# Hybrid recurrent decoder step: the SSD mixer's per-head row of cumulative sums, from a diagonal matrix per head to a selector matmul

## The chip, the cores and the metric

The kernel runs on one Trainium2 chip. Each of its eight cores runs the same program on its own eighth of the batch (one prompt sequence of 2048 tokens with 16 meta tokens, and 16 sample sequences of 4 tokens); no data passes between cores. The time is microseconds of the slowest core on the device. Each core has TensorE (matmul, PE in the profile, PEld its weight loads), VectorE (DVE), ScalarE (ACT), GpSimd (POOL) and SyncE (SP, which issues DMAs only). TensorE writes PSUM (8 banks); the others work from SBUF, and DVE and ACT read PSUM too.

## The reference, cut to what matters

Two layers. Layer 0 is an HGRN2 and GLA mixer with a SwiGLU FFN. Layer 1 is a Mamba-2 SSD mixer with a SwiGLU FFN. The change is in the SSD mixer, in the part inside a chunk:

```
def ssd_scan(x, dt, bm, cm, s0, a_neg):
    ...
    cum = jnp.cumsum(dtc * a_neg.reshape(g, r), axis=2)
    cum_t = jnp.moveaxis(cum, 2, -1)
    diff = cum_t[..., :, None] - cum_t[..., None, :]
    causal = jnp.tril(jnp.ones((c, c), dtype=bool))
    decay_ij = jnp.exp(jnp.where(causal, diff, -jnp.inf))
    xdt = xc * dtc[..., None]
    cb = jnp.einsum('bnigs,bnjgs->bngij', cc, bc)
    y_intra = jnp.einsum('bngrij,bnjgrp->bnigrp', cb[:, :, :, None] * decay_ij, xdt)
    decay_end = jnp.exp(cum[:, :, -1:] - cum)
    u = jnp.einsum('bnjgrp,bnjgs->bngrps', xdt * decay_end[..., None], bc)
    ...
    y_inter = jnp.einsum('bnigs,bngrps->bnigrp', cc, s_start) * jnp.exp(cum)[..., None]
```

There are 32 heads in 4 groups, a head has 64 channels, and a state is 128 wide. For each head a matrix exp(cum[i] - cum[j]) under a causal mask is needed, over a tile of tokens.

## The kernel before

The program runs two passes over the sequence of its core (8 tiles of 128 tokens each), pass 0 with an extra tile MS of 80 rows (64 sample rows and 16 meta rows). In each pass: layer 0's mixer, FFN, layer 1's mixer, FFN. Within a pass the tokens go in groups: MS first, then two groups of four tiles (512 tokens), so the SSD mixer treats 16 tiles of 128 rows and one of 80. Activations are kept transposed (features on partitions); the SSD part works with tokens on partitions.

The order of each engine's work is the order in which the code calls the helpers `mm`, `mm_multi`, `transpose_multi`, `act`, `tt`, `ts`, `stt`, `copy` and `dma`. A small tracker (`Prog.op`) notes who wrote and read each buffer and puts semaphore waits on later instructions; an engine runs its instructions strictly in order. Buffers come from an arena (`Arena`) that reuses the memory of closed scopes, and a buffer placed over an old one waits for the old one's last users. In the profile most work stands at the helper's line: L411 is `mm`, L422 `mm_multi`, L430 `transpose_multi`, L380 `act`, L384 `tt`, L387 `ts`, L391 `stt`, L401 a copy on DVE or POOL, L374 a DMA, L909 the square with a sum.

For each tile the SSD part (line 1091 on) does this:

- `prologue(t)`: dt by Exp and Ln on ACT, a = -dt*A on DVE (`stt`), its running sum over the tile's tokens by two matmuls, a DVE copy of it (cumS, tokens x 32 heads), ln(dt) - cum (ncum), exp(cum), the decays, and xw = x times a weight (a DVE product of 2048 columns). Then the four matmuls C B^T and their copy cbm.
- `middle(t, "pre")`: the part from the state and the state update; four matmuls and four products for yis, then four matmuls and eight DVE operations for ST, with four ACT copies.
- `epiB1(t-1)`: the gate and the norm of the tile before (POOL products, ACT squares, DVE scaling).
- `middle(t, "loop")`: 32 heads in a software pipeline. For head h, `stageA` makes on POOL the diagonal matrix Dg of cum[:, h] (one of four buffers), multiplies it on TensorE by a matrix of ones in float32 (this leaves cum[i] in every row) and adds the causal mask by a bfloat16 matmul. `stageB`, one step later, takes exp with the bias ncum[:, h] on ACT (L) and multiplies by cbm on DVE (M). `stageC`, three steps later, is two matmuls of 64 columns. The PSUM bank of stageA is one of three.
- `epiB2(t-1)`: 16 transposes and two copies of the tile before; `epiA(t)`: four DVE sums.

Behind a group's last tile come the `w_out` matmuls, whose weights are loaded by DMAs on POOL's queue into three buffers `wob`. Ahead of the first group of a pass, line 914 on makes negA and 32 diagonal matrices diagD, half on DVE and half on POOL.

## Time and profile before

| | us |
|---|---|
| median of 3 runs | 4055.06 (4052.79 to 4061.68) |
| the profiled execution's own time | 4056.59 |
| its span (slowest core, core 0) | 4055.0 |
| spans of the eight cores | 4026.6 to 4055.0 |

The page's first two parts are these, and a third line for its costliest POOL group:

```profile
PE 2746.4 (68%) x15525; PEld 1474.9 (36%) x15732; DVE 1536.8 (38%) x3615; ACT 1159.0 (29%) x2443; POOL 828.7 (20%) x1116
...
PEclk7587869985665967877799767868998768867898
...
L387 POOL TENSOR_SCALAR arena<-arena 128x128 f32<-128x128 f32 (+3 forms) x592 | 288.7, 493 | 383.9 <-PE bank L422 256.0
```

The first line gives for each engine its busy time, its share of the span and its number of instructions. The second shows the clock granted to TensorE in 40 equal slices of the span, in tenths of full speed (its two levels are 1.2 and 2.4 GHz, 0.50 and 1.00 in the rows below). The third is a group of instructions: engine and operation, output and input with their shapes, count, then busy time and mean ns of one, then the engine's idle time ahead of them and who ended it. The 544 diagonal matrices of the heads are in that group, with 32 diagD and 16 others.

### The profile page before, as it was taken

To read this page: it belongs to the slowest core of one execution; us is meant where nothing else is said; L and a number is where in the kernel's file an instruction comes from. 1 tells how busy PE (TensorE), PEld (TensorE's weight loads), DVE (VectorE), ACT (ScalarE), POOL (GpSimd) and SP (SyncE) were. 2 spreads that over 40 slices of the span, in tenths; PEclk is the share of its full clock that TensorE was granted. 3 is DMA by queue.
4 is the path that set the end of the run, shared out by engine and by line. 5 is a ranking of instruction groups with operands and counts; after the bars stand their busy time and mean duration, and the time that the engine had idled before them with its cause. 6 is when DMAs were issued, how large, how long until landed. Compare 5 with 4: busy or idle time off the path is not lost.

```text
span 4055.0 us, 55659 instructions; the slowest of 8 cores (4026.6 to 4055.0 us)
## 1 busy us (share of the span) xinstructions
PE 2746.4 (68%) x15525; PEld 1474.9 (36%) x15732; DVE 1536.8 (38%) x3615; ACT 1159.0 (29%) x2443; POOL 828.7 (20%) x1116
## 2 busy tenths in 40 slices
PE   2366658964663866776599546657988657856897
PEld 2122224433442443344244323222433443443343
DVE  0733442133462353435321315353124453363213
ACT  1133331122122343334211223332113442443212
POOL 0301011121121143124211101011112341143111
PEclk7587869985665967877799767868998768867898
DMA  7510106527556504520656251014635106404663
GB/s 158 122 20 5 21 1 84 61 29 109 160 176 75 78 2 42 75 31 2 68 68 64 59 114 21 1 22 57 79 36 85 21 5 81 63 1 42 84 67 78
DMA packets 359211, 239.89 MB, mean 59 GB/s; under 512 B 183027, under 2 KB 331283, under 8 KB 358691
## 3 DMA queue, kind: packets, MB, share of 16 engines
q0 software_dynamic: 336048, 191.27, 34.9%
q1 hardware_dynamic: 20438, 36.02, 3.2%
q10 hardware_dynamic: 2432, 9.05, 0.6%
q8 instruction: 141, 2.31, 0.2%
q14 instruction: 152, 1.25, 0.1%
HBM read 370.70 MB, written 33.79 MB: 100 GB/s over the span
## 4 chain that ended last, share of the span: by engine, by line
PE 55%; DVE 15%; DMA 12%; issue 9%; ACT 7%; POOL 1%; ACTq 0%; DVEq 0%; SPq 0%; POOLq 0%; another core or an unknown queue 0%
PE bank L411 45%; DVE arena L384 8%; PE bank L422 8%; ACT arena L380 6%; DVE arena L391 5%; DMA arena<-w_in 3%; DMA arena<-xp 3%; PE bank L430 3%; DMA arena<-w_out 2%; DVE arena L401 1%; DMA arena<-st_s 1%; POOL arena L384 1%; ACT arena L909 1%; DMA arena<-w_u 1%; DVE arena L641 1%
## 5 line engine op out<-in xcount | busy, mean ns | idle before, releaser
L411 PE MATMUL bank<-arena 128*128 128x512 bf16 (+5 forms) x10921 | 2199.5, 353 | 712.2 <-ACT arena L380 221.3
L411 PEld LDWEIGHTS bank<-arena 128*128 128x128 bf16 (+2 forms) x11128 | 1003.6, 105 | 1832.4 <-issue 994.6
L380 ACT ACTIVATE arena<-bank 128x512 bf16<-128x512 f32 (+9 forms) x741 | 398.6, 541 | 1906.2 <-PE bank L411 1392.6
L422 PE MATMUL bank<-arena 128*128 128x128 f32 (+12 forms) x3240 | 491.7, 295 | 319.5 <-ACT arena L380 128.6
L384 DVE TENSOR_TENSOR arena<-arena 128x128 bf16<-128x128 f32 (+7 forms) x833 | 414.6, 509 | 294.4 <-ACT arena L380 173.4
L422 PEld LDWEIGHTS bank<-arena 128*128 128x128 bf16 (+6 forms) x3240 | 344.3, 163 | 423.9 <-issue 399.5
L380 ACT ACTIVATE arena<-arena 128x512 bf16<-128x512 f32 (+10 forms) x750 | 350.8, 513 | 496.1 <-DVE arena L384 342.5
L401 DVE COPY arena<-bank 128x4 f32<-128x4 f32 (+8 forms) x392 | 156.8, 404 | 869.5 <-PE bank L411 648.5
L384 DVE TENSOR_TENSOR arena<-arena,bank 128x512 bf16<-128x512 f32 (+3 forms) x381 | 233.1, 612 | 553.4 <-PE bank L411 529.3
L380 ACT ACTIVATE arena<-bank,arena 128x128 f32<-128x128 f32 (+7 forms) x782 | 332.0, 432 | 348.9 <-PE bank L411 252.0
L391 DVE SCALAR_TENSOR_TENSOR arena<-arena 128x512 bf16<-128x512 f32 (+5 forms) x405 | 281.4, 735 | 312.5 <-ACT arena L380 291.4
L430 PE MATMUL bank<-arena 128*128 128x128 bf16 (+7 forms) x1364 | 202.1, 303 | 270.4 <-DMA arena<-xp 99.0
L384 POOL TENSOR_TENSOR arena<-arena 128x512 f32<-128x512 f32 (+4 forms) x182 | 227.2, 1272 | 696.4 <-ACT arena L380 365.0
L387 POOL TENSOR_SCALAR arena<-arena 128x128 f32<-128x128 f32 (+3 forms) x592 | 288.7, 493 | 383.9 <-PE bank L422 256.0
L430 PEld LDWEIGHTS bank<-arena 128*128 128x128 bf16 (+7 forms) x1364 | 160.6, 149 | 317.1 <-issue 296.1
L374 POOL DMA_DIRECT2D arena<-w_out x80 | 67.7, 861 | 593.0 <-DVE arena L384 350.8
L374 POOL DMA_DIRECT2D arena<-w_in x71 | 57.7, 820 | 482.9 <-PE bank L411 385.0
L384 DVE TENSOR_TENSOR arena<-bank,arena 128x512 f32<-128x512 f32 (+8 forms) x246 | 140.9, 598 | 36.3 <-PE bank L422 22.3
L401 DVE CAST arena<-bank 128x512 bf16<-128x512 f32 (+5 forms) x121 | 58.4, 483 | 225.8 <-PE bank L411 144.4
L374 POOL DMA_DIRECT2D arena<-w_g x44 | 39.0, 886 | 477.0 <-PE bank L411 449.5
L387 DVE TENSOR_SCALAR arena<-arena 128x128 bf16<-128x128 bf16 (+2 forms) x553 | 112.3, 267 | 34.0 <-ACT arena L380 33.4
L374 POOL DMA_DIRECT2D arena<-w_d x32 | 43.0, 1351 | 329.3 <-PE bank L411 329.3
(25 smaller groups left out, 402.4 us busy)
## 6 DMA issues: line engine op xcount, KB each, us to landing
arena<-w_in POOLq DMA_DIRECT2D x50, 1024.0 KB, 9.5
arena<-w_g POOLq DMA_DIRECT2D x44, 512.0 KB, 7.5
arena<-w_u POOLq DMA_DIRECT2D x44, 512.0 KB, 8.9
arena<-w_d POOLq DMA_DIRECT2D x32, 704.0 KB, 7.9
arena<-w_out POOLq DMA_DIRECT2D x40, 512.0 KB, 8.1
ss<-arena POOLq DMA_DIRECT2D x16, 1024.0 KB, 9.8
arena<-w_in POOLq DMA_DIRECT2D x16, 900.0 KB, 33.7
arena<-w_out POOLq DMA_DIRECT2D x40, 256.0 KB, 8.6
```

The lines of the kernel that those rows point to most:

```text
L374: P.op(eng, lambda e: e.dma_start(out=out, in_=in_), reads=reads, writes=writes, dma=True)
L380: P.op("scalar", lambda e: e.activation(out=out, in_=in_, func=func, scale=scale, bias=bias), reads=reads, writes=writes)
L384: P.op(eng, lambda e: e.tensor_tensor(out=out, in0=in0, in1=in1, op=op), reads=reads, writes=writes)
L387: P.op(eng, lambda e: e.tensor_scalar(out=out, in0=in0, scalar1=s1, scalar2=s2, op0=op0, op1=op1), reads=reads, writes=writes)
L391: P.op("vector", lambda e: e.scalar_tensor_tensor(out=out, in0=in0, scalar=scalar, in1=in1, op0=op0, op1=op1), reads=reads, writes=writes)
L401: P.op(eng, lambda e: e.tensor_copy(out=out, in_=in_), reads=reads, writes=writes)
L411: r = e.matmul(out, lhsT=l, rhs=rh, start=(first and i == 0), stop=(last and i == n - 1), **kw)
L422: r = e.matmul(o, lhsT=l, rhs=rh, start=st, stop=sp, **kw)
L430: r = e.transpose(out=o, in_=i_, identity=idn)
L641: r_ = e.tensor_tensor_scan(out=cum.ap[0:dk, 128 * t_:128 * t_ + 128], data0=onesf[0:dk, 0:128], data1=lf.ap[0:dk, 128 * t_:128 * t_ + 128 ...
L909: P.op("scalar", lambda e: e.activation(out=out, in_=in_, func=func, accum_out=accum_out), reads=reads, writes=writes)
```

## The change

A selector Sel is built once in each pass, by one DVE copy: Sel[k, h, :] is 1 where k = h and 0 elsewhere (32 partitions x 32 x 128). In `prologue`, cumS is transposed on TensorE (one float32 matmul by the identity into 32 rows x 128) and copied by ACT into cumT. In `stageA` the float32 matmul is then Sel[:, h, :] by cumT, which leaves cum[i] of head h in every row as before, with 32 rows of operands instead of 128. The POOL instruction of each head and the buffers Dg are gone. To make room in SBUF for Sel, xw and the sample stage's Bm have one buffer instead of two, and the tile MS, which is alone in its group, one smt and cbm.

```diff
             with A.scope():
                 negA = A.alloc("negA", [128, 32])
                 act(negA.ap[:, :], CV("alog"), AF.Exp, [cv.k()], [negA.k()])
+                Sel = A.alloc("Sel", [32, 32, 128])
+                copy(Sel.ap[0:32, :, :], identf[0:32, 0:32].unsqueeze(2).to_broadcast([32, 32, 128]), [mk.k()], [Sel.k()], eng="vector")
                 diagD = A.alloc("diagD", [128, 32, 128], BF16)
...
-                    smts = [A.alloc("smt", [128, 8, 32]) for _ in range(2)]
-                    xws = [A.alloc("xw", [128, 2048], BF16) for _ in range(2)]
-                    cbms = [A.alloc("cbm", [128, 4, 128], BF16) for _ in range(2)]
+                    NB2 = min(2, ntile)
+                    smts = [A.alloc("smt", [128, 8, 32]) for _ in range(NB2)]
+                    cumTs = [A.alloc("cumT", [32, 128]) for _ in range(NB2)]
+                    xws = [A.alloc("xw", [128, 2048], BF16)] * NB2
+                    cbms = [A.alloc("cbm", [128, 4, 128], BF16) for _ in range(NB2)]
                     yis = A.alloc("yis", [128, 2048])
-                    Dgs = [A.alloc("Dg", [128, 128]) for _ in range(4)]
...
                         copy(cumS, bank[0:R, 0:32], [bk], [smt.k(2)], eng="vector")
+                        cumT = cumTs[t % NB2]
+                        tbank_, tbk_ = PS(pool=(0, 1))
+                        transpose_multi([(tbank_[0:32, 0:R], cumS, identf[0:R, 0:R])], [smt.k(2), mk.k()], [tbk_])
+                        copy(cumT.ap[0:32, 0:R], tbank_[0:32, 0:R], [tbk_], [cumT.k()], eng="scalar")
                         act(ncum, dtS, AF.Ln, [smt.k(0)], [smt.k(3)])
                         tt(ncum, ncum, bank[0:R, 0:32], ALU.subtract, [smt.k(3), bk], [smt.k(3)])
...
                         def stageA(h):
-                            Dg = Dgs[h % 4]
-                            ts(Dg.ap[0:R, 0:R], identf[0:R, 0:R], cumS[:, h:h + 1], 1.0, ALU.mult, ALU.mult, [smt.k(2), mk.k()],
-                               [Dg.k()], eng="gpsimd")
                             rbank, rbk = PS(pool=(1, 2, 3))
-                            mm_multi([(rbank[0:R, 0:R], onesf[0:R, 0:R], Dg.ap[0:R, 0:R], True, False, None),
+                            mm_multi([(rbank[0:R, 0:R], Sel.ap[0:32, h, 0:R], cumT.ap[0:32, 0:R], True, False, None),
                                       (rbank[0:R, 0:R], identb[0:R, 0:R], nmaskb[0:R, 0:R], False, True, None)],
-                                     [Dg.k(), mk.k()] + CBK, [rbk])
+                                     [cumT.k(), Sel.k()] + CBK, [rbk])
                             return rbank, rbk
...
-                Bms = [A.alloc("Bm", [64, 512], BF16) for _ in range(2)]
+                Bms = [A.alloc("Bm", [64, 512], BF16)] * 2
```

On TensorE, at the prologue of a group's first tile of 128 rows; `-` and `+` mark what stands there before and now, L422 with 128x32 are the two sums, 128x128 x4 is C B^T, and 32x128 is the output of the new transpose:

```order
 L411 MATMUL bank<-arena 128x512 x128
 L422 MATMUL bank<-arena 128x32 x2
+L430 MATMUL bank<-arena 32x128
 L422 MATMUL bank<-arena 128x128 x4
 L411 MATMUL bank<-arena 128x512 x8
```

The transpose stands between the sums and C B^T, so C B^T and all that follows on TensorE is now behind the wait for DVE's copy of cumS.

On ScalarE, at the prologue of the tile MS (80 rows; the other 16 tiles have the same pattern with 128x32 and 32x128):

```order
 L380 ACTIVATE arena<-bank,arena 128x16
 L380 ACTIVATE arena<-bank 80x512 x4
-L380 ACTIVATE arena<-arena 80x32 x5
+L380 ACTIVATE arena<-arena 80x32 x2
+L380 ACTIVATE arena<-bank 32x80
+L380 ACTIVATE arena<-arena 80x32 x3
 L380 ACTIVATE arena<-bank 128x256
 L380 ACTIVATE arena<-bank 128x512 x36
```

The copy into cumT stands behind the first two activations (Exp and Ln for dt) and ahead of the Ln of ncum and the exponentials of the cumulative sum.

## Rows read from the trace of the kernel before

**Rows 1.** Busy time by stretch (us and count), PEclk is the granted clock; the head loops.

```profile
1200.00:1216.00 16.00, 15.87 (x146) 15.49 (x144) 6.86 (x29) 9.28 (x29) 9.99 (x25) 0.50 0.01 2
...
1420.00:1425.00 5.00, 5.00 (x31) 4.62 (x32) 2.05 (x8) 2.17 (x7) 1.88 (x5) 0.50 0.01 2
1425.00:1437.00 12.00, 11.81 (x115) 9.80 (x115) 6.82 (x23) 8.35 (x23) 8.02 (x20) 1.00 0.01 3
...
3671.00:3683.00 12.00, 11.57 (x117) 9.66 (x116) 6.74 (x23) 8.47 (x24) 7.49 (x19) 1.00 0.01 2
```

**Rows 2.** Timeline (start, us, engine, what): one head at clock 0.50.

```profile
1466.12 0.88 PE L422 MATMUL bank<-arena 128*128 128x128 f32 x3
...
1466.38 0.38 POOL L387 TENSOR_SCALAR arena<-arena 128x128 f32<-128x128 f32 x1 [0.42 <-PE bank L411]
...
1466.80 0.31 PE L411 MATMUL bank<-arena 128*128 128x64 bf16 x2
...
1466.92 0.88 PE L422 MATMUL bank<-arena 128*128 128x128 f32 x3
```

**Rows 3.** Timeline: four heads at clock 1.00.

```profile
1433.48 0.52 PE L422 MATMUL bank<-arena 128*128 128x128 f32 x3
...
1434.16 1.22 POOL L387 TENSOR_SCALAR arena<-arena 128x128 f32<-128x128 f32 x3 [0.35 <-PE bank L411]
...
1434.20 1.65 ACT L380 ACTIVATE arena<-bank,arena 128x128 f32<-128x128 f32 x4 [0.36 <-PE bank L411]
...
1434.81 1.58 DVE L384 TENSOR_TENSOR arena<-arena 128x128 bf16<-128x128 f32 x4 [0.43 <-ACT arena L380]
...
1435.48 0.52 PE L422 MATMUL bank<-arena 128*128 128x128 f32 x3
```

**Rows 4.** Timeline, PE: first and last stageC of the first and last of 16 loops.

```profile
1420.63 0.31 PE L411 MATMUL bank<-arena 128*128 128x64 bf16 x2
...
1438.25 0.22 PE L411 MATMUL bank<-arena 128*128 128x64 bf16 x2 [0.36 <-DVE arena L384]
...
3666.13 0.27 PE L411 MATMUL bank<-arena 128*128 128x64 bf16 x2 [1.95 <-DVE arena L384]
...
3683.49 0.22 PE L411 MATMUL bank<-arena 128*128 128x64 bf16 x2 [0.29 <-DVE arena L384]
```

**Rows 5.** Timeline, PE: float32 weight loads with 64 and 128 rows, clock 0.50.

```profile
1029.60 6.90 PEld L422 LDWEIGHTS bank<-arena 64*128 64x128 f32 x32 [5.80 <-issue]
...
1043.54 1.57 PEld L430 LDWEIGHTS bank<-arena 128*128 128x128 f32 x8 [7.04 <-issue]
```

**Rows 6.** Timeline: the prologue of two tiles, and the first exponentials of the loop behind.

```profile
1405.82 0.83 PE L422 MATMUL bank<-arena 128*128 128x32 f32 x8 [3.20 <-ACT arena L380]
...
1442.61 0.19 DVE L401 COPY arena<-bank 128x32 f32<-128x32 f32 x1 [1.39 <-PE bank L422]
...
1443.66 2.59 DVE L384 TENSOR_TENSOR arena<-arena 128x32 f32<-128x32 f32 x2 [0.57 <-ACT arena L380]
...
1460.18 0.87 ACT L380 ACTIVATE arena<-bank,arena 128x128 f32<-128x128 f32 x3
```

**Rows 7.** Timeline: transposes behind a loop at clock 1.00, and eight at 0.50.

```profile
1570.63 1.05 PE L430 MATMUL bank<-arena 128*128 128x128 bf16 x16
...
1581.33 1.01 PE L430 MATMUL bank<-arena 128*128 128x128 bf16 x8 [9.65 <-DVE arena L391]
```

**Rows 8.** Groups by form, then timeline: a broadcast copy, and where layer 1 begins.

```profile
L401 DVE COPY arena<-arena 64x2048 f32<-64x2048 f32 x1 | 1.2, 1211 | 0.0
...
931.99 2.79 PE L430 MATMUL bank<-arena 64*128 64x64 f32 x24 [34.72 <-DMA arena<-st_c]
...
3063.27 8.82 PE L411 MATMUL bank<-arena 128*128 128x512 bf16 x32 [12.38 <-DMA arena<-w_in]
```

**Rows 9.** Timeline, POOL: the third w_out load of a group.

```profile
1583.22 1.14 POOL L374 DMA_DIRECT2D arena<-w_out  x1 [2.89 <-DVE arena L391]
```

**Rows 10.** Groups by form: DVE's product M of the heads, all of it.

```profile
L384 DVE TENSOR_TENSOR arena<-arena 128x128 bf16<-128x128 f32 x512 | 149.4, 299 | 145.7 <-PE bank L422 53.9 <-ACT arena L380 44.7 <-PE bank L411 19.1
```

More of the change, by code:

```diff
@@ L922, in layer1_mixer, with layer1_group @@
                     try:
-                        layer1_group(g, negA, diagD)
+                        layer1_group(g, negA, diagD, Sel)
                     except _Cut:
                         pass
-        def layer1_group(g, negA, diagD):
+        def layer1_group(g, negA, diagD, Sel):
             kind, c0, n = g
@@ L1109, in prologue @@
                         l0 = 128 * t
-                        smt, xw, cbm = smts[t % 2], xws[t % 2], cbms[t % 2]
+                        smt, xw, cbm = smts[t % NB2], xws[t % NB2], cbms[t % NB2]
                         dtS, aS, cumS, ncum = smt.ap[0:R, 0, :], smt.ap[0:R, 1, :], smt.ap[0:R, 2, :], smt.ap[0:R, 3, :]
@@ L1141, in middle @@
                         l0 = 128 * t
-                        smt, xw, cbm = smts[t % 2], xws[t % 2], cbms[t % 2]
+                        smt, xw, cbm = smts[t % NB2], xws[t % NB2], cbms[t % NB2]
                         dtS, aS, cumS, ncum = smt.ap[0:R, 0, :], smt.ap[0:R, 1, :], smt.ap[0:R, 2, :], smt.ap[0:R, 3, :]
@@ L1175, in middle @@
                         cutpoint(5)
+                        cumT = cumTs[t % NB2]
                         def stageA(h):
-                            Dg = Dgs[h % 4]
-                            ts(Dg.ap[0:R, 0:R], identf[0:R, 0:R], cumS[:, h:h + 1], 1.0, ALU.mult, ALU.mult, [smt.k(2), mk.k()],
-                               [Dg.k()], eng="gpsimd")
                             rbank, rbk = PS(pool=(1, 2, 3))
-                            mm_multi([(rbank[0:R, 0:R], onesf[0:R, 0:R], Dg.ap[0:R, 0:R], True, False, None),
+                            mm_multi([(rbank[0:R, 0:R], Sel.ap[0:32, h, 0:R], cumT.ap[0:32, 0:R], True, False, None),
                                       (rbank[0:R, 0:R], identb[0:R, 0:R], nmaskb[0:R, 0:R], False, True, None)],
-                                     [Dg.k(), mk.k()] + CBK, [rbk])
+                                     [cumT.k(), Sel.k()] + CBK, [rbk])
                             return rbank, rbk
```

## The prediction

> **What bounds the kernel now.** I read the busy time by stretch first, then the timeline of single heads, then the chain between two loops. The change touches the SSD part of layer 1: 16 tiles of 128 rows and one of 80.
>
> A head loop has two regimes. At the start TensorE is granted 0.50 (1.2 GHz) and is busy 5.00 of 5.00 us; then the clock goes to 1.00 (2.4 GHz) for the rest [rows 1]. At 0.50 a head takes 0.80 us: the float32 group of stageA starts at 1466.12, stageC at 1466.80, the next stageA at 1466.92. POOL's diagonal matrix takes 0.38 and then waits 0.42 for TensorE [rows 2], so here TensorE is the bound and POOL has slack.
>
> At 1.00 a head takes 0.50 us, in fours. StageA starts at 1433.48 and ends at 1434.00, exp starts at 1434.20, the product M at 1434.81, and the stageA four heads later is at 1435.48: 2.00 us for 4 heads [rows 3]. That is a ring: C(h) needs M(h), and A(h+4) stands behind C(h) on TensorE. ACT alone needs 1.65 for four, 0.41 a head. POOL is not in the ring: it starts the matrix for A(h+4) at 1434.16 and needs 0.41, so it is ready at about 1434.57, and that stageA starts at 1435.48, 0.9 us later.
>
> A loop lasts from its first stageC to its last: 1420.63 to 1438.47 is 17.84 us, 3666.13 to 3683.71 is 17.58 [rows 4]. The 16 loops add up to 288.5 us, 18.03 each. That is 0.57 a head over 31 steps after 0.22 for the last: 6 to 8 heads at the low clock, the others at the high one.
>
> Between two loops DVE sets the time: the prologue's chain releases the weight and xw products at 1443.66, ST and yis follow, and the first exponentials of the next loop are at 1460.18 [rows 6], behind ST's copies and the squares on ACT.
>
> **The change part by part.**
>
> *POOL's 544 matrices go.* In both regimes they were ready before TensorE wanted them, so taking them away gives nothing by itself. Could POOL have slowed DVE? DVE's product M takes 299 ns on average over all 512 of the large tiles [rows 10], and 0.395 each in a row of four where ACT's pace of 0.41 sets it [rows 3]. The Trainium skill says on its page "SBUF — State Buffer", section "Who interferes with whom", that a DVE instruction with two SBUF inputs and a GpSimd instruction that reads SBUF block one another for a whole instruction. By that rule M could have stood up to one 0.38 us matrix behind POOL, 512 times, 195 us of DVE time in all. The mean of 299 ns leaves no room for this, so I take zero.
>
> *The float32 matmul has 32 rows instead of 128.* No row has 32. The nearest are 64 rows, 6.90 us for 32 loads with their short matmuls, 0.216 each, and 128 rows, 1.57 for 8, 0.196 each, both at the low clock [rows 5]. Fewer rows are not quicker. So a head at 0.50 keeps 0.80 us. The bounds: if the float32 part cost nothing, the ring would still hold 0.50 a head; above, I see no reason for more than 0.85.
>
> *The granted clock.* This is the term that decides. The 80-row loop keeps TensorE as busy as the others, 15.87 of 16 us, and its clock stays at 0.50 to the end [rows 1]. All 16 loops with 128 rows go to 1.00 after about 5 us of the same kind of work; the first one is in the rows. The two kinds of loop run the same instructions back to back; what differs is how much of the array an operand fills. After the change the float32 matmuls, most of stageA's 0.68 us of a head's 0.80 [rows 2], fill 32 rows. The nearest row is thus the 80-row loop, and the new loop lies beyond it. I take it that the clock stays at 0.50 through all 16 loops. Then a loop is 28 heads at 0.80 and a last four of about 2.2 us, 24.7 us, 16 of them 395 us: **+107 us**. Bounds: 0 if the rise comes as before; 16 x (31 x 0.85 + 0.22) = 425, +137, at the top.
>
> The Trainium skill says otherwise: "TensorE: Matmul & The Clock Gate", section "What's actually happening", has the clock set by how busy the PE has been, with no word of how many rows work. By that rule the new loop, as busy as the old, rises as before and this term is nothing. The 80-row loop, busy 15.87 of 16 us at 0.50, speaks against it. It is the first rival below.
>
> *What follows a loop.* The 16 transposes of the tile before take 1.05 us at 1.00 and 1.01 for eight at 0.50, so about 1.9 for 16 [rows 7]. DVE's copy of them stands ahead of epiA, on the path. 12 tiles have them: 12 x 0.85 = **+10 us** (0 to 12), only if the clock stays low.
>
> *The prologue.* Before, the copy of cumS ends at 1442.80 and the weight product starts at 1443.66 [rows 6]. Now ACT has the cumT copy ahead of its Ln and exponentials, and this needs the transpose, which needs cumS. After the cumS copy: 0.2 until TensorE starts, 0.6 for a float32 transpose (stageA's 0.68 less its bfloat16 pass), 0.2 to ACT, 0.35 for the copy (an exp of 128x128 takes 0.37 to 0.41), 0.3 for Ln, 0.1 to DVE, 0.2 each for its two small operations, which ended 0.30 after the copy before. That is 2.15 less 0.30, some 1.8; part of it overlaps, as neighbours on DVE start 0.1 apart. I take 1.6 us a tile. Behind it DVE's chain up to 1460.18 has no slack, so all shows: 17 x 1.6 = **+27 us**; bounds 1.0 and 2.2, so 17 to 37. The four C B^T matmuls wait too, but their copy is used only in the loop.
>
> *Sel.* The nearest copy, float32 with the same broadcast, is 2048 columns in 1.21 us [rows 8]; 4096 columns are 2.4 us, and there are two. In pass 0 DVE's chain leads to the load of st_c, for which TensorE waits 34.72 us up to 931.99: all of 2.4 shows. In pass 1 TensorE waits for w_in up to 3063.27, which hides the copy in part: 0 to 2.4. **+3 us** (2 to 5).
>
> *Buffers.* Without Dg and with one xw, the second wob buffer lies over y instead of Dg and L. Its load now waits, like the third one, for DVE's scaling of y, which released that one at 1583.22 [rows 9]; by then the second had been issued. Loads take 8 us, so the second w_out block comes about 1 us late in each of 4 groups: **+4 us** (0 to 8). The single xw is written a whole loop after it was last read, and the single Bm was already made behind the store of the sample before on POOL's queue: nothing.
>
> **The sum.** 107 + 10 + 27 + 3 + 4 = 151 us, on the profiled execution's own 4056.6: 4207.6. The median of the runs is 1.5 below that execution, so 4206.
>
> **The rivals.**
>
> *The clock rises as before.* For it: 16 of 16 loops with 128-row operands do it, and two bfloat16 groups of each head keep 128 rows. Against it: the 80-row loop. Then 27 + 3 + 4 = 34 us: 4089.
>
> *The ring holds everything.* The 32-row matmuls turn out so short that a head takes 0.50 at either clock. The loops are 16 x (31 x 0.50 + 0.22) = 251.5, -37 us, against +34: 4052, no change. Against it: the 64-row loads, no quicker than the 128-row ones.
>
> *Faster: TensorE's share falls and the ring with it.* With POOL gone and stageA's float32 part short, its latency in the ring (0.52 of 2.00) shrinks and ACT's pace of 0.41 takes over. Loops of 16 x (31 x 0.41 + 0.22) = 207, -82 us, with +34: 4007. It decides from the point at which a head averages under (288.5 - 34)/16 less 0.22, over 31: 0.51 us, where it is 0.57 now. For it: ACT is at 1.65 of 2.00 in the ring; against it: what stands in the ring is latency that the change doesn't touch.
>
> **How the numbers follow.** About 0.2% (8 us) can be told from no change. Clock stays low: 0.75, with its own range 4170 to 4240 (prologue 1.0 to 2.2 a tile, a head 0.77 to 0.83). Clock as before: 0.12. Ring, no change: 0.05. Faster: 0.08. The range reaches down to the first rival and leaves about 2 in 10 outside: 4080 to 4243. Faster 0.08, same 0.05, slower 0.87.
>
> **What would show it.** Right: the loops' stretches granted 0.50 to the end, TensorE busy throughout, 0.80 us between stageCs and some 25 us a loop; weight product 1.6 us later after the cumS copy; POOL idle in the loops; every other stage as long as before. Wrong: a clock of 1.00 late in the loops (the first rival), or stageC intervals under 0.6 us while the clock is at 0.50 (the other two). If the 32-row matmul has a cost of its own, the interval at 0.50 is not 0.80.

## The result, and the profile after

The changed kernel takes 4309.55 us (median of ten runs, 4302.62 to 4558.76), the kernel before 4061.82 us in the same comparison; the ratio is 1.0615, 95% interval 1.06 to 1.063. It is 6% slower. (In some executions of most kernels here one or both dies show a lower clock and take longer, as the longest of these ten; ratios leave them out, medians don't.) The forecast was slower, 4206 us, with a range of 4080 to 4243: the sign is right, the size is short by some 100 us.

The page of the changed kernel, its slowest core:

```profile
span 4297.7 us, 53591 instructions; the slowest of 8 cores (4265.8 to 4297.7 us)
...
PE 2990.7 (70%) x15542; PEld 1589.3 (37%) x15749; DVE 1536.3 (36%) x3617; ACT 1161.2 (27%) x2460; POOL 578.7 (13%) x572
...
PEclk8587779956759556955699776769988558756898
```

GpSimd has lost the work that the change takes from it. The busy time by stretch in the first head loop (columns as in [rows 1]) shows the clock:

```profile
1426.00:1431.00 5.00, 5.00 (x26) 3.66 (x25) 1.24 (x5) 1.79 (x5) 0.00 (x0) 0.50 0.00 0
1431.00:1443.00 12.00, 12.00 (x60) 8.29 (x58) 3.42 (x12) 4.08 (x12) 0.00 (x0) 0.50 0.01 3
1443.00:1456.00 13.00, 13.00 (x67) 9.03 (x64) 3.59 (x13) 4.61 (x13) 0.00 (x0) 0.50 0.00 0
```

TensorE is granted 0.50 (1.2 GHz) from the first head to the last and is busy all the time, where the kernel before went to 1.00 (2.4 GHz) after 5 us [rows 1]. So are the other 15 loops. The second reading is the count: 26 products in 5 us, where [rows 1] has 31 in 5 us at the same clock. A head has got longer at an equal clock. First and last stageC of the first and of the last loop (timeline, TensorE):

```profile
1426.07 0.32 PE L411 MATMUL bank<-arena 128*128 128x64 bf16 x2
...
1456.84 0.27 PE L411 MATMUL bank<-arena 128*128 128x64 bf16 x2 [0.78 <-DVE arena L384]
...
3894.68 0.27 PE L411 MATMUL bank<-arena 128*128 128x64 bf16 x2 [1.81 <-DVE arena L384]
...
3925.40 0.27 PE L411 MATMUL bank<-arena 128*128 128x64 bf16 x2 [0.79 <-DVE arena L384]
```

The first loop takes 31.0 us (17.84 before, [rows 4]), the last 31.0 too, and so does each between them. Two heads of it, TensorE and its weight loads:

```profile
1439.92 1.01 PE L422 MATMUL bank<-arena 32*128 32x128 f32 x3
...
1440.64 0.10 PEld L422 LDWEIGHTS bank<-arena 128*128 128x128 bf16 x1 [0.23 <-issue]
...
1440.73 0.32 PE L411 MATMUL bank<-arena 128*128 128x64 bf16 x2
1440.97 0.50 PEld L422 LDWEIGHTS bank<-arena 32*128 32x128 f32 x2
1440.97 1.01 PE L422 MATMUL bank<-arena 32*128 32x128 f32 x3
```

From stageA to stageC is 1440.73 - 1439.92 = 0.81 us and from there to the next stageA 0.24; [rows 2] has 0.68 and 0.12. A head takes 1.05 us, 0.25 more than before at the same clock. The rows of the weight loads say where: the load for the mask product has the load engine idle for 0.23 us ahead of it, and the float32 load starts at 1440.97, with its product, not ahead of it. In the kernel before, the same view at the same clock shows the loads of stageA starting at 1466.07, 0.05 us ahead of their product at 1466.12 and behind the running stageC, and all three in one uninterrupted row:

```profile
1466.07 0.56 PEld L422 LDWEIGHTS bank<-arena 128*128 128x128 f32 x3
```

The weight loads of the first loop by form (count, busy us, mean ns of one, idle ahead of them) show that this is the rule in every head and not one head's accident:

```profile
L422 PEld LDWEIGHTS bank<-arena 32*128 32x128 f32 x54 | 13.4, 308 | 2.4
...
L422 PEld LDWEIGHTS bank<-arena 128*128 128x128 bf16 x28 | 2.9, 102 | 6.3 <-issue 6.3
```

Ahead of the 28 mask loads the load engine is idle for 6.3 us, 0.23 each.

The prologue of the second tile, changed kernel (the answer to [rows 6]), and the selector table in pass 0:

```profile
1461.21 0.19 DVE L401 COPY arena<-bank 128x32 f32<-128x32 f32 x1 [1.39 <-PE bank L422]
...
1461.55 0.37 PE L430 MATMUL bank<-arena 128*32 128x128 f32 x1 [0.44 <-DVE arena L401]
1462.02 0.27 ACT L380 ACTIVATE arena<-bank 32x128 f32<-32x128 f32 x1 [5.33 <-PE bank L430]
...
1463.31 2.59 DVE L384 TENSOR_TENSOR arena<-arena 128x32 f32<-128x32 f32 x2 [0.51 <-ACT arena L380]
...
912.66 2.27 DVE L401 COPY arena<-arena 32x4096 f32<-32x4096 f32 x1
```

The copy of the cumulated sum ends at 1461.40 and the weight product starts at 1463.31, 1.91 us, where it was 0.86: 1.05 us more.

To split the difference I use one profiled execution of each kernel and the mean over its eight cores: for each core the 16 loops from first stageC to last, and all the rest of its span. By this mean the change costs 4280.3 - 4039.1 = 241.2 us.

| kernel | 16 loops | rest | mean span |
|---|---|---|---|
| before | 287.1 | 3752.0 | 4039.1 |
| changed | 495.9 | 3784.4 | 4280.3 |
| rows128 | 274.8 | 3804.7 | 4079.5 |
| rows96 | 386.3 | 3779.2 | 4165.5 |
| rows64 | 497.7 | 3802.5 | 4300.2 |
| late128 | 275.0 | 3765.6 | 4040.6 |
| late32 | 495.9 | 3786.7 | 4282.6 |
| bufs | 287.9 | 3767.1 | 4055.0 |
| twice32 | 687.1 | 3818.8 | 4505.8 |
| split3 | 223.7 | 3792.7 | 4016.4 |
| split3m | 225.9 | 3763.3 | 3989.2 |
| split3m_d4 | 179.3 | 3755.6 | 3934.9 |
| before_d4 | 244.6 | 3763.1 | 4007.7 |
| hi32 | 271.2 | 3776.0 | 4047.3 |

The kernels were measured on several chips, and one profiled execution of each is not more than that. Where the clock stays at 0.50 the loops' sum is equal on all eight cores to 0.3 us; where it rises the cores lie up to 5 us apart (284.3 to 289.2 in the kernel before, 272.4 to 276.6 in rows128). The rest repeats worse (in rows128 the last stretch of two cores was 45 and 52 us longer than the mean of the other six; the mean span of other executions of the kernel before, on three chips, lies between 4037 and 4069 us), so of it only differences seen in the short gaps between two loops are used below.

The change costs 208.8 us in the loops, where 107 was forecast, and 32.4 in the rest, where 44 was. The open question was thus the loops: why is a head 0.25 us longer at an equal clock? My theory: the loss is two things, both from the 32 rows; the clock that isn't raised, and weight loads that TensorE doesn't pull ahead when two consecutive operands differ in their rows.

### The profile page after: what moved, and what is told of

Read it like the earlier page. It is cut to its first block, busy times and chain, and to the rows that moved or that the text cites. A ratio compares the mean times of both kernels' runs of the same rounds, so it can differ in the third digit from the quotient of the medians.

```text
span 4297.7 us, 53591 instructions; the slowest of 8 cores (4265.8 to 4297.7 us)
## 1 busy us (share of the span) xinstructions
PE 2990.7 (70%) x15542; PEld 1589.3 (37%) x15749; DVE 1536.3 (36%) x3617; ACT 1161.2 (27%) x2460; POOL 578.7 (13%) x572
## 4 chain that ended last, share of the span: by engine, by line
PE 57%; DVE 14%; DMA 12%; issue 8%; ACT 7%; POOL 1%; ACTq 0%; DVEq 0%; SPq 0%; POOLq 0%
PE bank L411 41%; PE bank L422 13%; DVE arena L384 7%; ACT arena L380 6%; DVE arena L391 5%; DMA arena<-w_in 3%; DMA arena<-w_out 3%; DMA arena<-xp 3%; PE bank L430 3%; DVE arena L401 1%; DMA arena<-st_s 1%; POOL arena L384 1%; ACT arena L909 1%; DMA arena<-w_u 1%; POOL arena L387 1%
## 5 line engine op out<-in xcount | busy, mean ns | idle before, releaser
L411 PE MATMUL bank<-arena 128*128 128x512 bf16 (+5 forms) x10921 | 2229.8, 357 | 703.6 <-ACT arena L380 218.0
L411 PEld LDWEIGHTS bank<-arena 128*128 128x128 bf16 (+2 forms) x11128 | 1024.8, 107 | 1794.1 <-issue 965.3
L422 PE MATMUL bank<-arena 32*128 32x128 f32 (+12 forms) x3240 | 727.6, 342 | 321.4 <-ACT arena L380 114.5
L380 ACT ACTIVATE arena<-bank 128x512 bf16<-128x512 f32 (+10 forms) x758 | 402.9, 534 | 1991.1 <-PE bank L411 1402.9
L422 PEld LDWEIGHTS bank<-arena 128*128 128x128 bf16 (+6 forms) x3240 | 448.8, 182 | 584.4 <-issue 523.1
L430 PE MATMUL bank<-arena 128*128 128x128 bf16 (+8 forms) x1381 | 213.4, 311 | 275.5 <-DMA arena<-xp 100.0
L430 PEld LDWEIGHTS bank<-arena 128*128 128x128 bf16 (+8 forms) x1381 | 167.3, 153 | 323.1 <-issue 302.1
L391 DVE SCALAR_TENSOR_TENSOR arena<-bank,arena 128x128 f32<-128x128 f32 (+3 forms) x156 | 49.7, 373 | 116.2 <-ACT arena L380 116.2
```

Source lines behind the costliest of these rows:

```text
L380: P.op("scalar", lambda e: e.activation(out=out, in_=in_, func=func, scale=scale, bias=bias), reads=reads, writes=writes)
L391: P.op("vector", lambda e: e.scalar_tensor_tensor(out=out, in0=in0, scalar=scalar, in1=in1, op0=op0, op1=op1), reads=reads, writes=writes)
L411: r = e.matmul(out, lhsT=l, rhs=rh, start=(first and i == 0), stop=(last and i == n - 1), **kw)
L422: r = e.matmul(o, lhsT=l, rhs=rh, start=st, stop=sp, **kw)
L430: r = e.transpose(out=o, in_=i_, identity=idn)
```

## How many rows

Three kernels give the selector product other numbers of rows, the added ones zero in both operands, so values and instruction count stay. For 128 rows (for 96 and 64, the number is replaced everywhere):

```
-Sel = A.alloc("Sel", [32, 32, 128])
-copy(Sel.ap[0:32, :, :], identf[0:32, 0:32].unsqueeze(2).to_broadcast(...
+Sel = A.alloc("Sel", [128, 32, 128])
+copy(Sel.ap[0:128, :, :], identf[0:128, 0:32].unsqueeze(2).to_broadcast(...
-cumTs = [A.alloc("cumT", [32, 128]) for _ in range(NB2)]
+cumTs = [A.alloc("cumT", [128, 128]) ...]      # and set to zero once a group
-(rbank[0:R, 0:R], Sel.ap[0:32, h, 0:R], cumT.ap[0:32, 0:R], True, False, None)
+(rbank[0:R, 0:R], Sel.ap[0:128, h, 0:R], cumT.ap[0:128, 0:R], True, False, None)
```

**128 rows (rows128).** 

> The changed kernel with the selectors and the transposed cumulated sum on 128 partitions instead of 32, the rows 32 to 127 zero: the products' values are the same, the same instructions stand in the head loops, and only the rows that TensorE is given differ. Theory (the 32 rows are the cause of the whole loss in the head loops, both the clock that stays at 0.50 and the 1.00 to 1.04 us that a head takes at it): the clock rises to 1.00 as in the kernel before, the 16 loops take 288 us in sum again instead of 496, and the time is 4310 - 207 = about 4100 us, that is 35 to 43 us above the kernel before (prologue 18, the rest behind the loops and buffers). Rival (the rows have no part in it; the reading of the selectors, the missing GpSimd work or the place of the transposed sum makes a head long): loops stay at 31 us and the time at 4290 to 4320 us.

Measured: ratio to the kernel before 1.0065 (1.0014 to 1.0115), that is some 26 us more where 35 to 43 were expected. The stretches of its first loop:

```profile
1415.50:1418.50 3.00, 3.00 (x22) 2.76 (x21) 0.88 (x3) 1.43 (x4) 0.00 (x0) 0.51 0.00 0
1421.00:1431.00 10.00, 9.69 (x98) 8.11 (x97) 5.62 (x21) 7.29 (x22) 0.00 (x0) 1.00 0.01 3
```

The clock rises to 1.00, and the loops are 274.8 us. The rival falls: selectors, the transposed sum and the idle GpSimd cost the loops nothing. It also shows something the forecast priced at nothing: 274.8 is 12 us less than the 287.1 of the kernel before. Most of it is the pace at 1.00: over all cores and loops a head takes 0.486 us there in the mean instead of 0.512, and a loop has 24 such heads, 10 us in 16 loops. The group of VectorE's product M, the answer to [rows 10]:

```profile
L384 DVE TENSOR_TENSOR arena<-arena 128x128 bf16<-128x128 f32 x512 | 145.3, 291 | 136.2 <-PE bank L422 45.3 <-ACT arena L380 41.5 <-PE bank L411 19.9
```

**96 rows (rows96).** 

> As the kernel with 128 rows, with 96 rows (32 of values, 64 of zeros). Theory that splits the loss in two: a head is long at 0.50 because TensorE doesn't load the next weights behind a running product when consecutive operands have 32 rows and 128 rows, which 96 rows may not show; then a head at 0.50 takes 0.80 us as in the kernel before. If the clock also stays at 0.50, loops of 24.7 us, 395 us in sum, and 4100 + 107 = about 4205 us, what was forecast for the change; if it rises, about 4100 us. Rival (each row less makes a head longer in proportion): 0.86 us a head, some 4235 us. Rival (anything under 128 rows has the full stall): 31 us a loop, about 4310 us.

Measured: ratio 1.0326 (1.0297 to 1.0356), 4194.68 us. Stretches of the first loop, then heads:

```profile
1424.50:1429.50 5.00, 5.00 (x32) 4.62 (x33) 1.76 (x6) 2.30 (x7) 0.00 (x0) 0.50 0.00 0
1429.50:1448.00 18.50, 17.76 (x114) 16.08 (x113) 6.85 (x24) 8.78 (x25) 0.00 (x0) 0.50 0.01 2
...
1432.24 0.56 PEld L422 LDWEIGHTS bank<-arena 96*128 96x128 f32 x3
1432.30 0.88 PE L422 MATMUL bank<-arena 96*128 96x128 f32 x3
...
1432.97 0.31 PE L411 MATMUL bank<-arena 128*128 128x64 bf16 x2
...
1433.10 0.88 PE L422 MATMUL bank<-arena 96*128 96x128 f32 x3
```

This is the kernel that I had forecast: the clock stays at 0.50, a head takes 0.80 us as in [rows 2], the loads start 0.06 us ahead of their products again, a loop takes 24.1 us (forecast 24.7), and the time is 4195 where the forecast for the change said 4206. The two effects come apart here: 96 rows lose the clock and keep the early loads.

**64 rows (rows64).** 

> As before with 64 rows (32 of values, 32 of zeros). Theory (the stall comes with operands of a smaller kind than 128 rows, 64 as well as 32): 1.00 to 1.04 us a head, clock at 0.50 all through, about 4310 us. Rival (in proportion to the rows, 0.80 at 128 and 1.02 at 32): 0.95 us a head, loops of 29 us, about 4275 us. Rival (only 32 rows stall): 0.80 us a head at 0.50, about 4205 us.

Measured: ratio 1.0643 (1.0593 to 1.0693), 4320.63 us by two runs.

```profile
1442.68 1.01 PE L422 MATMUL bank<-arena 64*128 64x128 f32 x3
1443.49 0.32 PE L411 MATMUL bank<-arena 128*128 128x64 bf16 x2
1443.73 1.01 PE L422 MATMUL bank<-arena 64*128 64x128 f32 x3
```

Again 0.81 and 0.24, 1.05 us a head, as with 32 rows. It isn't a matter of proportion: 64 and 32 cost the same, 96 and 128 cost the same, at an equal clock.

The rows of the weights and of the moving operand were changed together in all three, so which of the two counts isn't shown.

## Where in the head the 0.25 us are

**The 32-row product twice (twice32).** In stageA the selector product is repeated behind itself:

```
 mm_multi([(rbank[0:R, 0:R], Sel.ap[0:32, h, 0:R], cumT.ap[0:32, 0:R], True, False, None),
+          (rbank[0:R, 0:R], Sel.ap[0:32, h, 0:R], cumT.ap[0:32, 0:R], False, False, None),
```

> The changed kernel with the f32 selector product issued twice in a row in every head (the sum on the bank is then doubled, and the outputs are not the reference's). It measures the product of 32 rows without the change to other operands ahead of it and behind it. Theory (the product itself costs what the one of 128 rows cost in the kernel before, 0.35 + 0.21 = 0.57 us at 0.50, and the lost 0.24 us sit where the rows change): a head goes from 1.02 to about 1.60 us, some 4600 us. Rival (the 32-row product itself is 0.23 us slower than one of 128 rows): 1.82 us a head, some 4715 us.

Measured by one run, where some 4600 were expected: 4525.18 us. Timeline:

```profile
1459.75 1.44 PE L422 MATMUL bank<-arena 32*128 32x128 f32 x5
...
1460.97 0.32 PE L411 MATMUL bank<-arena 128*128 128x64 bf16 x2
...
1461.22 1.44 PE L422 MATMUL bank<-arena 32*128 32x128 f32 x5
```

A head takes 1.47 us, 0.42 more than with one product. My 1.60 was too high, since I took over the 0.57 us that the product lasts in its place between others; the rival's 1.82 is out. Repeated behind its like, a 32-row float32 product costs 0.42 us, so it isn't slow in itself. The gap between stageC and the next stageA is 0.25 us as with one product: the loss belongs to the change of operand, once into the 32-row group and once out of it. The load of the mask product again has the load engine idle for 0.23 us ahead of it.

**bf16 operands (hi32).** Based on split3m below (three bf16 parts, 128 rows), with the selector product cut to its first 32 rows:

```
-(rbank[0:R, 0:R], Sel.ap[:, h, 0:R], cumT.ap[:, 0:R], True, False, None)
+(rbank[0:R, 0:R], Sel.ap[0:32, h, 0:R], cumT.ap[0:32, 0:R], True, False, None)
```

> The version with three bf16 parts and the products three heads behind, with the selector product given only its first 32 rows, that is the first of the three parts (the others are left out of the sum, so the outputs are less exact). It asks whether TensorE's lost time at 32 rows belongs to f32 operands or to any. Theory (the next weights are loaded late whenever consecutive operands change between 32 and 128 rows, bf16 too, about 0.12 us on either side at 0.50): TensorE's four products, some 0.36 us, and the two losses make 0.60 us a head, which now binds: loops of 19 us instead of 14.1, and 3989 + 16 x 5 = about 4070 us by the mean of the cores. Rival (only f32 weights are loaded late): loops stay at 14 us and the time at 3989 us.

Measured by one run: 4062.77 us, mean span 4047.3 against 3989.2 for its base with 128 rows.

```profile
1471.76 0.50 PE L422 MATMUL bank<-arena 32*128 32x128 bf16 x2
...
1472.06 0.32 PE L411 MATMUL bank<-arena 128*128 128x64 bf16 x2
...
1472.30 0.50 PE L422 MATMUL bank<-arena 32*128 32x128 bf16 x2
```

The step behind stageC is 0.24 us again and a head takes 0.54, now set by TensorE (busy 10.00 of 10.00 us from 1473 on, at 0.50): loops of 17.0 us instead of 14.1. The head was forecast at 0.60, the loops at 19; the direction and the place are right, the size was too high, since the four products without a border take 0.32 us (two stageAs of split3m that wait for nothing, at 1470.47 and 1470.79) and not 0.36. That leaves 0.22 for two borders. It isn't float32 that matters but the rows.

The kernel before has such borders too, in layer 0's mixer: eight bf16 products whose operands have 128 and 64 rows by turns, at 0.50 (a timeline shows a merged row by its first form). Below it are their weight loads by form.

```profile
325.60 1.80 PE L422 MATMUL bank<-arena 128*128 128x128 bf16 x8
...
L422 PEld LDWEIGHTS bank<-arena 64*128 64x128 bf16 x4 | 0.4, 102 | 0.5
L422 PEld LDWEIGHTS bank<-arena 128*128 128x128 bf16 x3 | 0.3, 105 | 0.3
```

They start 0.22 us apart, and the load engine is idle for some 0.12 us ahead of each load. Eight transposes of 128x128 in bf16, with equal rows and at the same clock, take 1.01 us [rows 7], 0.11 apart. The price of a border, 0.11 us, thus stood in the trace of the kernel before.

The Trainium skill has two sentences on this on its page "TensorE: Matmul & The Clock Gate". The section "LDWEIGHTS (loading the stationary operand)" says that a 32x128 load takes as long as a 128x128 one, as only the columns count. The load alone nearly agrees: 308 ns in the mean for the 32-row one at 0.50, above, and 325 for the 128-row one in the kernel before, below. But a plan made from it misses the 0.25 us. The section "Step-by-step: what each phase is for" has weight loads pulled ahead of running products if the row groups don't conflict or the load goes to a background buffer. That they are pulled ahead among 96 and 128 rows and not between 32 or 64 and 128 is what these runs show; which of the two conditions fails isn't shown. Nor is it shown that the late load is the cause: it could as well be the sign of a TensorE that finishes what is running before it goes on at such a border. The place and the price are the same under both readings.

```profile
L422 PEld LDWEIGHTS bank<-arena 128*128 128x128 f32 x10 | 2.7, 325 | 0.0
```

## The prologue, the table and the buffers

**The late transposition, 128 rows (late128) and 32 rows (late32).** The transposition of the cumulated sum and its copy on ScalarE move from ahead of the exponentials to the end of prologue(t), behind the copy of cbm; no other line changes.

```
 copy(cumS, bank[0:R, 0:32], [bk], [smt.k(2)], eng="vector")
-transpose_multi([(tbank_[0:32, 0:R], cumS, identf[0:R, 0:R])], ...)
-copy(cumT.ap[0:32, 0:R], tbank_[0:32, 0:R], ..., eng="scalar")
 ...
 copy(cbm.ap[0:R, :, 0:R], ...)
+transpose_multi(...)   # the same two
+copy(cumT...)
```

> The kernel with 128 rows, and in each prologue the transposition of the cumulated sum and its copy on ScalarE moved from their place before the exponentials to the prologue's end, behind the product of the B and C matrices; the head loop that reads the copy starts some us later. Theory (the copy stands in the prologue's chain and costs 1.05 us in each of 17): 18 us less than the kernel with 128 rows, about 4082 us. Rival (the chain of the prologue is covered or the wait turns up again in front of the first head): less than 4 us of difference.

> The changed kernel with its 32 rows, and only the transposition of the cumulated sum and its copy moved to the end of each prologue. Theory (the copy costs 1.05 us in each of 17 prologues, whatever the rows): the loops stay at 31 us, and the time is 4310 - 18 = about 4292 us. The runs with 128 rows showed 29 us between the two places by the mean of four cores, of which the gaps between loops explain some 10; if moving gives less than 5 us here, the gain there came from something else.

Measured: with 128 rows the ratio to the kernel before is 1.0013 (0.9999 to 1.0028). With 32 rows 4305.91 us by two runs, ratio 1.0569 (1.0442 to 1.0696): no difference from the changed kernel that these runs could tell. The twelve gaps between two loops of a group are steadier: they sum to 328.6 us in the changed kernel and 321.1 in late32, and to 322.5 in rows128 and 315.6 in late128. So moving the copy gives 7 us in twelve gaps, some 0.6 us a tile: part of the 1.05 us comes back, not all, and the 18 us of both expectations were too many. The 39 us that lie between the two mean spans of rows128 and late128 are mostly not the copy's: the profiled execution of rows128 is an unusually long one, 12 us of it in the last stretch of the two cores told above. By the mean span of all the executions that the ratios rest on (medians 4057.9 and 4045.1) the move is worth 13 us, and the kernel before has 4047.2 on the same chip.

**Table and buffers alone (bufs).** The kernel before plus the selector table, unread, and the changed buffers:

```
+Sel = A.alloc("Sel", [128, 32, 128])
+copy(Sel.ap[0:32, :, :], identf[0:32, 0:32].unsqueeze(2).to_broadcast(...
-xws = [A.alloc("xw", [128, 2048], BF16) for _ in range(2)]
+xws = [A.alloc("xw", [128, 2048], BF16)] * NB2
-Dgs = [A.alloc("Dg", [128, 128]) for _ in range(4)]
+Dgs = [... Sel.ap[:, 28 + q_, :] ...]
-Bms = [A.alloc("Bm", [64, 512], BF16) for _ in range(2)]
+Bms = [A.alloc("Bm", [64, 512], BF16)] * 2
```

> The kernel before (GpSimd's diagonal matrices, ones as weights) with what else the change brings: the selector table built on VectorE in each pass and never read, one buffer instead of two for xw and Bm, one set of prologue buffers for the small tile, and the positions in memory that follow. The diagonal matrices lie in the part of the table that no copy fills. Theory of the forecast (table 3 us, buffers 4 us): +7 us on the kernel before, 0.2%. Rival (all of the change's rest costs nothing): 0. Rival (the +12 us that the kernel with 128 rows and the late copy shows outside its loops all come from here): +12 us.

The diagonal matrices do overlap what the copy fills (partitions 0 to 31 of the last four selectors), other than the expectation says; as the table is never read, this changes no value.

Measured: ratio 1.0017 (0.9968 to 1.0066), which is +7 us between -13 and +27; the mean span of the profiled execution is 16 us higher, but on the chip of this run the medians of the mean spans are 4055.1 and 4050.9 for the kernel before, 4 us apart. Inconclusive between 0, 7 and 12. What is sure is that the twelve gaps don't change (311.8 against 312.5 us), so none of it is in them, and that the table's copy takes 2.27 us in each pass.

With that the gaps can be split: 312.5 before, 328.6 after, +16.1. bufs gives -0.7; rows128, which has the new prologue at the old clock, +10.7 on bufs, 0.9 us in each of twelve tiles; the changed kernel, which has the low clock, another +6.1 (rows96, at the low clock too, has +5.7 on rows128). The last is what follows a loop at 0.50; the 16 transposes take 1.86 us instead of the 1.05 of [rows 7]:

```profile
1513.96 1.86 PE L430 MATMUL bank<-arena 128*128 128x128 bf16 x16
```

The twelve gaps hold 16 of the 32 us that the change costs outside the loops; the other half is not explained by a run, and differences of that size show up in the rest between executions of one kernel.

## Versions meant to beat both

**Three bf16 parts (split3).** GpSimd, which the change frees, splits the cumulated sum, and one bf16 product of 128 rows takes the float32 one's place:

```
+copy(spl.ap[0:R, 0, :], cumS, ..., eng="gpsimd")                               # first part
+tt(spr.ap[0:R, 0, :], cumS, spl.ap[0:R, 0, :], ALU.subtract, ..., eng="gpsimd")
+copy(spl.ap[0:R, 1, :], spr.ap[0:R, 0, :], ..., eng="gpsimd")                  # second part
+tt(spr.ap[0:R, 1, :], spr.ap[0:R, 0, :], spl.ap[0:R, 1, :], ALU.subtract, ..., eng="gpsimd")
+copy(spl.ap[0:R, 2, :], spr.ap[0:R, 1, :], ..., eng="gpsimd")                  # third part
+transpose_multi([(tv_[:, 0:R], spl..., identb[0:R, 0:R])], ...)                # 128 rows, the last 32 zero
+copy(cumT.ap[:, 0:R], tv_[:, 0:R], [tbk_], [cumT.k()], eng="scalar")
-(rbank[0:R, 0:R], Sel.ap[0:32, h, 0:R], cumT.ap[0:32, 0:R], True, False, None)
+(rbank[0:R, 0:R], Sel.ap[:, h, 0:R], cumT.ap[:, 0:R], True, False, None)       # Sel and cumT in bf16
```

> A version meant to beat both: the cumulated sum is split on GpSimd into three bf16 parts (their sum keeps the f32 value to its last bits), transposed as one bf16 tile of 128 rows (32 each, 32 of zeros) at the prologue's end, and each head is one bf16 product with a bf16 selector of 128 rows that adds the three parts, instead of the f32 product, which runs as two. Theory (PE sets a head at 0.50, the two f32 instructions take 0.57 of its 0.80 us, one bf16 takes some 0.2): 0.45 us a head at 0.50, then ScalarE's 0.37 us exponential with its issue is the bound, loops of 14 to 15 us, 232 us in sum against 275 with 128 rows in f32; about 4025 us, 0.9% below the kernel before. Rival (the ring through four buffers, 0.46 to 0.50 us a head, stays the bound, and the lighter TensorE keeps its clock at 0.50): loops of 17 us, about 4068 us.

Measured by four runs: 4023.13, 4042.49, 4095.75 and 4191.50 us, too few for a ratio; the quickest of the kernel before in the same comparison took 4061.19. Loops 223.7 us in sum, 14.0 each (expected 14 to 15), at a clock of 0.50 from end to end in four of five. The theory's time of a head holds, though the clock stays low as in the rival; that ScalarE sets it doesn't hold, since the ring could still be taken away with gain (split3m_d4 below). But the rest is 41 us above the kernel before, 14 of them in the twelve gaps (326.5 against 312.5), and the timeline of a prologue shows one reason:

```profile
1476.42 0.24 POOL L384 TENSOR_TENSOR arena<-arena 128x32 f32<-128x32 f32 x1
...
1476.67 2.59 DVE L384 TENSOR_TENSOR arena<-arena 128x32 f32<-128x32 f32 x2 [0.56 <-ACT arena L380]
...
1477.15 2.21 POOL L384 TENSOR_TENSOR arena<-arena 128x32 f32<-128x32 f32 x1
...
1480.28 0.27 PE L430 MATMUL bank<-arena 128*128 128x128 bf16 x1 [4.33 <-POOL arena L401]
```

GpSimd's second subtraction takes 2.21 us, the first, at 1476.42, took 0.24: the second stands beside VectorE's long product with two inputs in SBUF (the second instruction of the row of 2.59 us, from 1476.97 to 1479.26), which started ahead of it; it ends 0.1 us behind it. On this core that is so in 13 of the 16 tiles; in the other three, where the product isn't running when the subtraction starts, it takes 0.24. TensorE waits for it, and so do the products of the next tile, which are queued behind. The Trainium skill's page "SBUF — State Buffer", section "Who interferes with whom", says that a VectorE instruction with two SBUF inputs and a GpSimd instruction that reads SBUF contend for one port under a lock; this row agrees with it, with 2.0 us lost in one instruction.

**The same, transposed later (split3m).** The transposition and its copy move between the two groups of products in middle(t, "pre"):

```
+def cum_parts(t):          # the transposition and the copy
 ...
     tt(yis.ap[0:R, cs_]..., ALU.mult, [bk, smt.k(4)], [yis.k(gq)])
+cum_parts(t)
 for gq in range(4):        # the products that update ST
```

> The version with the three bf16 parts, with the transposition of the parts and its copy placed between the two groups of products that stand ahead of each head loop, so that TensorE and ScalarE don't wait at the prologue's end for GpSimd's parts (in the trace of the first version a GpSimd subtraction of 128x32 took 2.21 us beside VectorE's 2.59 us weight product, and TensorE began the products at 1480.28 only after it). Theory (2 to 3 us in each of 16 tiles): the gaps between loops of one group fall by 2 us, and the time is some 30 us lower than that of the first version, 4016 - 30 = about 3985 us by the mean of the cores, 1% and more below the kernel before. Rival (another wait of the prologue, the exponential behind the squares of ScalarE, sets the first head anyway): within 10 us of the first version.

Measured: 4005.75 us, ratio 0.9865 (0.9829 to 0.9901), mean span 3989.2 against 4016.4, 27 us where 30 were expected. The mechanism holds by half only: the twelve gaps fall from 326.5 to 314.0 us, 1.0 each and not 2, the loops rise by 2, and the other 17 us lie where two executions of one kernel differ as much. That the sum came so near is luck.

**Four heads behind, four banks (split3m_d4 and before_d4).** In both the same two lines:

```
-rbank, rbk = PS(pool=(1, 2, 3))
+rbank, rbk = PS(pool=(0, 1, 2, 3))
-DLY = 3
+DLY = 4
```

> The same with the products with M four heads behind instead of three, and four banks instead of three for the decay matrices. Theory (in the loops of the first version ScalarE's exponentials come four in a row in 1.47 us and then wait 0.3 us for the ring): a head goes from 0.43 to 0.38 us, 13 us a loop instead of 14, 16 us less. Rival (TensorE at 0.50 is the bound with its four products a head): no change.

> The kernel before, untouched but for the products with M four heads behind instead of three and four banks instead of three. It measures what the ring costs that I named as the bound at full clock (2.00 us for four heads). Theory: at 1.00 a head falls from 0.50 to some 0.42 us, what TensorE's own row shows between two heads without a wait; with some seven heads at 0.50 clock and 0.80 us in each loop, 25 x 0.08 = 2 us a loop, 32 us in sum, about 4030 us. Rival (GpSimd's diagonal matrix at 0.40 us a head, or ScalarE, binds as closely): under 10 us.

Measured: split3m_d4 takes 3956.84 us, ratio 0.9746 (0.9718 to 0.9774); before_d4 4017.08 us, ratio 0.9895 (0.9867 to 0.9924). A timeline of each, before_d4 first, at clock 1.00:

```profile
1548.16 0.52 PE L422 MATMUL bank<-arena 128*128 128x128 f32 x3
...
1548.58 0.52 PE L422 MATMUL bank<-arena 128*128 128x128 f32 x3
```

The stageAs follow at 0.42 us, where [rows 3] has 2.00 us for four: the ring was a bound, and taking it away shortens the loops of the kernel before by 43 us (forecast 32). Distance and banks were changed together, so what each gives isn't shown. In split3m_d4, stretches and then the exponentials:

```profile
1500.00:1503.00 3.00, 2.94 (x36) 2.58 (x36) 2.27 (x9) 2.49 (x8) 0.00 (x0) 0.50 0.00 0
1503.50:1511.00 7.50, 6.36 (x79) 4.92 (x78) 5.77 (x21) 5.87 (x20) 0.00 (x0) 1.00 0.02 4
...
1464.02 3.08 ACT L380 ACTIVATE arena<-bank,arena 128x128 f32<-128x128 f32 x9 [0.25 <-DVE arena L384]
```

Nine exponentials stand in one row, 0.34 us each, where three heads behind they came by fours with waits between. But in the stretch at 1.00 ScalarE is busy 5.87 and TensorE 6.36 of 7.50 us, so what sets the pace there isn't shown. The loops fall from 225.9 to 179.3 us, 47 us where 16 were forecast. I had left out the clock: at 0.50 from end to end in seven of eight loops of split3m, it goes to 1.00 in every loop here. The likely reason, argued and not tested by itself, is that a TensorE that doesn't wait for the ring is fuller at the start (2.94 of 3.00 us at the clock of 0.50; split3m has 2.74 of 3.00 at the start of its second loop). This kernel beats the one before by 2.5% and the changed one by 8.2%.

## Why the prediction was right and wrong

**Right: the clock.** "I take it that the clock stays at 0.50 through all 16 loops": it does, in 96, 64 and 32 rows, and not in 128. The reading behind it was the 80-row loop of [rows 1], busy 15.87 of 16 us at 0.50. Its price was +107 us. Measured it is 386.3 - 274.8 = 111.5 us against the same kernel with 128 rows. That it is the rows was read from one loop of another size; rows96, which differs from rows128 in nothing else, bears it out. The Trainium skill, page "TensorE: Matmul & The Clock Gate", section "What's actually happening", has the clock set by how busy the PE has been; rows96 was busy 5.00 of 5.00 us at 0.50 and was not raised, so the trace doesn't agree, and the first rival (4089 us) falls with it. Why the rows count isn't shown.

**Wrong: "Fewer rows are not quicker. So a head at 0.50 keeps 0.80 us. ... above, I see no reason for more than 0.85."** This is the step that failed, and it carries the whole miss. A head takes 1.05 us: 495.9 - 386.3 = 109.6 us in the loops, which missed their forecast by 102. The rows I took the price from, 32 loads of 64 rows in 6.90 us and eight of 128 in 1.57 [rows 5], are each a run of operands with equal rows. They show what a load costs among its like and can't show what it costs between 32 and 128 rows, which is what each head does twice. There were such borders to ask about, eight products 0.22 us apart instead of 0.11 at 325.60 in the trace of the kernel before, but I compared averages of like with like. Two borders a head at that price give 0.80 + 0.22 = 1.02 us. The upper bound was therefore not a bound: it came from seeing no reason, not from a row.

**Wrong, small: GpSimd's matrices "gives nothing by itself".** With 128 rows, where the loop has TensorE work of the same kind and size as the kernel before, the loops fall by 12.3 us, 0.8 each. VectorE's product M takes 291 ns in the mean instead of the 299 of [rows 10], 4 us in 512 of them, and stands in the ring; so the step took zero where the mean left room for some 8 ns each. The rest is not explained. It is small beside the 221 us that the rows cost.

The three add up: -12.3 + 111.5 + 109.6 = 208.8 us in the loops.

**The prologue, +27 forecast.** 1.05 us a tile on the chain measured where I had 1.6, and 0.9 in the gaps, so about 15 us. I had put ScalarE's three small operations behind the copy one after another; the copy takes 0.27 and the Ln follows 0.17 after its start. On the chain that is 17.9 us if all 17 tiles are like this one, at the lower bound of 17; in what shows, it is just under. "So all shows" held for 0.9 of the 1.05 us.

**What follows a loop, +10 forecast:** 6.1 us in twelve gaps. The transposes do take 0.8 us longer, but not all of it shows. **Table and buffers, +7 forecast:** 2.27 us a table measured, the buffers' part open.

**The rivals.** "The ring holds everything" and "faster" needed a head under 0.60 us at 0.50. Neither came, but the ring itself was rightly read: taking it away gave 43 us in before_d4. I used it only as a rival and not as a hint that at 1.00 a shorter float32 product could not have helped much without it. The last sentence of the forecast, that a cost of the 32-row product's own would show in the interval at 0.50, named the place where the miss was found, though the cost is the border's and not the product's.

## What to carry to other kernels

Replacing a matrix of 128 rows by one of 32 saved TensorE nothing here: its weight load took 308 ns instead of 325, between operands of 32 or 64 rows and ones of 128 TensorE lost some 0.12 us twice a head, and the higher clock was lost as well. If a small operand stands among full ones, pad it with zero rows to 128 and measure: here that alone took the ratio to the kernel before from 1.0615 to 1.0065. A price taken from a row of like operands says nothing of a mix: look for a row in which the forms change by turns. And when one engine is freed in a pipelined loop, look first at the ring: one head more of distance and a fourth bank gave 1.05% in the kernel before and 1.2% in the last version, more than the 12 us of the work that was taken away.

## What the runs showed of the hardware

- At a granted 0.50, a head with one float32 product of 96 or 128 rows takes 0.80 us, with 64 or 32 rows 1.05 us. The weight loads start 0.05 us ahead of their product in the first case and with it in the second. With bf16 operands of 32 rows the step behind stageC is 0.24 us too, instead of 0.12.
- In the head loops of rows128, all operands with 128 rows, the granted clock rose from 0.50 to 1.00 in every loop. It stayed at 0.50 through every loop of 24 to 31 us when those of one product in each head had 96, 64 or 32 rows, with TensorE busy 5.00 of 5.00 us. With bf16 operands of 128 rows and waits for the ring (split3m, loops of 14 us) it stayed at 0.50 in seven of eight.
- In the kernel before, bf16 products with 128 and 64 rows by turns start 0.22 us apart at 0.50, ones with equal rows 0.11.
- A GpSimd subtraction of 128x32 took 2.21 us when it started behind a VectorE product of 128x2048 with two inputs in SBUF, and 0.24 us without one.
- Back to back, 32-row float32 products of 128 columns cost 0.42 us each at 0.50.
